# Forget-gate block of a four-layer model: convolution taps dealt out anew, accumulating transfers that read HBM, two tiles of an out-projection begun earlier

## The chip, the cores and the metric

The kernel is written in Bass for one NeuronCore of a Trainium2 chip. The metric is the device time of one execution in microseconds. The engines are named as the profile names them: PE (TensorE), DVE (VectorE), ACT (ScalarE), POOL (GpSimd), SP (SyncE, which only issues transfers here).

## What is computed

One sequence of 512 tokens, width 1024, goes through four residual mixers (A, B, C, A) and then a second block with sparse attention and a feed-forward part, which the change does not touch. All is float32. Cut to what matters:

```python
def conformer_conv_mixer(h, w_in, conv_w, conv_b, ln_g, ln_b, w_out):      # layers A, twice
    val, glu_gate, z = jnp.split(h @ w_in, 3, axis=-1)                      # 3 x 2048 channels
    u = causal_depthwise_conv(val * jax.nn.sigmoid(glu_gate), conv_w) + conv_b   # 31 taps
    u = jax.nn.silu(layer_norm(u, ln_g, ln_b))
    return (u * jax.nn.silu(z)) @ w_out

def forgetting_attention_mixer(h, w_in, f_bias, q_norm_g, k_norm_g, w_out): # layer B, 16 heads of 128
    q, k, v, z, f_logit = split(h @ w_in); q, k = rms_norm(q), rms_norm(k)
    logits = q.k / sqrt(128) + c[t] - c[s], causal;  o = softmax(logits) @ v
    return (o * jax.nn.silu(z)) @ w_out
```

## The kernel before

**Products.** A float32 product is made of three matmuls of rounded parts: high weight by high activation (`HH,WH`), high weight by low activation (`HL,WH`), low weight by high activation (`HH,WL`). Activations lie transposed: a tile is 128 channels by 512 tokens, 16 tiles in the inner width. Weights come in chunks of 1 MB, in the order of the list `specs`; SP loads each into one of two raw buffers `WR` (`load_chunk`). Each chunk has two halves of 128x1024. ACT rounds a half to `WH` (`split_hi`). The low part `WL = WR - WH` is made by POOL (`split_lo`) in one of two ways, chosen by `summed(i, n)`: by a POOL subtraction (`TENSOR_TENSOR WL<-WR,WH`), or ACT first writes `WL = -WR` rounded and POOL issues an accumulating transfer that adds the raw weights (`dma_add`, the rows `DMA WL<-WR`), 512 KB each.

**Layer A** (`layer_a_*`) runs in slots. Slots 0 to 15 each make one tile of gate and value on PE (`gemm_low_last` twice, 48 matmuls); ACT takes the sigmoid and DVE multiplies, which gives the convolution's input `U[slot]`. Slots 16 to 28 make one tile of z each (24 matmuls); three more z products come later (`Z_LATE`), two of them as cover for the layer norm's statistics. The 31-tap convolution of the 16 tiles is done beside it, in the order of a plan (`conv_plan`, which is host code): a tile of `CHAIN` is accumulated in a PSUM bank by DVE, one `SCALAR_TENSOR_TENSOR ps<-AR,VEC,ps` for each tap; a tile in `POOL_TAPS` has its first taps (30 is all) done by ACT, which writes the scaled product, and POOL, which adds it (`TENSOR_TENSOR AR<-AR`, with `SQ` or `DG` where the product lies there). A chain is begun by writing tap 30 into its bank: by ACT for the first three chains, and for the other nine (`PE_BEGINS`) by PE, which does taps 30 and 29 as float32 matmuls with a diagonal matrix that ACT makes (`DIAG`, in the tile HT). So the rows `ps<-AR,HT` of PE are these taps alone. When a tile is done PE turns it (four transposes, `ps<-ident,AR`) and DVE takes its moments (`BATCH_NORM_STATS2`). PE needs `U[s]` before it begins the gate of slot s+2 (the bank), and it turns the last tiles behind the z product of slot 29, in program order.

**Layer B** (`layer_b_*`) has a loop `for h in range(18)` in which head h's q and k are made, head h-1's scores, head h-2's weighting. At h = 3, 7 and 11 the values of the next four heads are made (`values_tensor`) from two chunks of kind "deep" (`V_CHUNK`). After the loop `project_tensor` multiplies the 16 tiles `BZ` with `b_w_out`, tile after tile into 8 banks. Six of these products (tiles 0 and 1 into banks 0 to 2) already stand in the loop at h = 16 and 17 (`early_tensor`), where PE waits for the last heads' softmax. The high and low parts of a tile are made by `part_scalar` on ACT and `part_low` on POOL or DVE.

Within an engine the order is the order in which the functions are called; engines meet only at semaphores (`wait_ge`).

## Time and profile before

| | |
|---|---|
| median of 3 runs | 2570.66 us (2569.61 to 2573.34) |
| the profiled execution | 2571.78 us, its span 2570.0 us |
| busy share of the span | PE 99%, PE weight loads 80%, DVE 57%, ACT 49%, POOL 59% |
| granted TensorE clock | 0.996 of full speed over the span |
| moved by transfers | 302.36 MB, 118 GB/s on average |
| layer A, first time | about 20 to 398 us of the span |
| layer B | about 398 to 970 us |
| layer A, second time | about 1410 to 1795 us |

Rows of a timeline or of groups give start, duration, engine, line, operation, `out<-in` by the program's names without buffer numbers, shapes, and in brackets the idle time before and what ended it. A line is that of the helper that records an operation, so rows are told apart by their tiles. Consecutive rows of one kind are merged (x15); their durations overlap, so the pitch is read from the starts.

### The profile page before, as it was taken

The numbers are of one execution on the slowest core, as the hardware profiler recorded it, in microseconds if no ns is written. First come the engines' busy times: TensorE is split into PE (matmuls) and PEld (weight loads), VectorE is DVE, ScalarE is ACT, GpSimd is POOL, SyncE is SP. The second block draws the span as 40 slices with busy tenths as digits, with TensorE's granted clock in tenths as the row PEclk, the third lists the DMA queues.
The fourth block names the chain that finished last, engine by engine and source line by source line (L and its number), as shares of the span: only waits on it lengthen the run. The fifth ranks groups of instructions, "written<-read, shape, count | busy, mean of one in ns | idle before, by whom it ended". The sixth has DMA issues, their size and how long they took to land.

```text
span 2570.0 us, 31678 instructions
## 1 busy us (share of the span) xinstructions
PE 2531.8 (99%) x11969; PEld 2043.8 (80%) x11969; DVE 1465.1 (57%) x2432; ACT 1258.7 (49%) x1972; POOL 1509.6 (59%) x994
## 2 busy tenths in 40 slices
PE   8999999999999999999999999999999999999998
PEld 6777787878888787888888877878877778788887
DVE  6999774155574605444441899977498753522202
ACT  5887644265676623222232688754245553422322
POOL 2999765444453555444455599956534547644653
PEclk9999999999999999999999999999999999999999
DMA  7775432255455222222222677442322142222221
GB/s 198 176 175 151 115 107 100 98 146 138 143 145 146 86 98 96 93 95 94 99 98 99 153 180 178 128 115 99 133 83 87 66 144 99 84 97 98 99 99 66
DMA packets 69715, 302.36 MB, mean 118 GB/s; under 512 B 7787, under 2 KB 8011, under 8 KB 55996
## 3 DMA queue, kind: packets, MB, share of 16 engines
q1 hardware_dynamic: 49308, 225.11, 25.8%
q0 software_dynamic: 20256, 75.23, 13.7%
q8 instruction: 95, 1.56, 0.2%
q14 instruction: 56, 0.46, 0.1%
HBM read 236.23 MB, written 5.89 MB: 94 GB/s over the span
## 4 chain that ended last, share of the span: by engine, by line
PE 87%; DVE 7%; ACT 2%; DMA 2%; issue 1%; POOL 1%; SPq 0%; DVEq 0%; POOLq 0%; ACTq 0%
PE ps L64 85%; PE ps L67 2%; DVE AR L81 2%; DVE HL L81 1%; DVE AR L73 1%; DMA WR<-in_weights 1%; DMA WL<-WR 1%; ACT AR L70 1%; DVE X L73 1%; POOL AR L73 0%; DVE ps L81 0%; ACT L70 0%; ACT WL L70 0%; ACT HH L70 0%; ACT HT L70 0%
## 5 line engine op out<-in xcount | busy, mean ns | idle before, releaser
L64 PE MATMUL ps<-HH,WH 128*128 128x512 f32 x3080 | 1220.1, 396 | 4.3 <-ACT HH L70 1.2
L64 PE MATMUL ps<-HL,WH 128*128 128x512 f32 x3080 | 1193.8, 390 | 1.3 <-DVE HL L81 1.3
L73 POOL TENSOR_TENSOR WL<-WR,WH 128x1024 fp32r<-128x1024 f32 (+1 forms) x294 | 737.5, 2528 | 648.8 <-ACT WH L70 648.7
L64 PE MATMUL ps<-HH,WL 128*128 128x512 f32 x3080 | 1094.8, 390 | 3.3 <-DMA WL<-WR 3.3
L64 PEld LDWEIGHTS ps<-HH,WH 128*128 128x128 f32 x3080 | 579.2, 188 | 145.7 <-issue 12.8
L64 PEld LDWEIGHTS ps<-HL,WH 128*128 128x128 f32 x3080 | 579.5, 188 | 123.9 <-issue 4.3
L64 PEld LDWEIGHTS ps<-HH,WL 128*128 128x128 f32 x3080 | 578.1, 188 | 125.1 <-DMA WL<-WR 4.2
L70 ACT ACTIVATE WH<-WR 128x1024 fp32r<-128x1024 f32 (+1 forms) x405 | 410.6, 1047 | 492.3 <-PE ps L64 452.5
L81 DVE SCALAR_TENSOR_TENSOR ps<-AR,VEC,ps 128x512 f32<-128x512 f32 x654 | 454.6, 752 | 17.7 <-ACT ps L70 10.7
L73 POOL TENSOR_TENSOR AR<-AR 128x512 f32<-128x512 f32 x200 | 301.8, 1785 | 18.1 <-ACT AR L70 10.8
L70 ACT ACTIVATE AR<-ps 128x512 f32<-128x512 f32 (+3 forms) x265 | 132.1, 522 | 275.0 <-PE ps L64 178.7
L115 POOL DMA_DIRECT2D WL<-WR x111 | 125.7, 1132 | 205.1 <-ACT WL L70 205.1
L73 DVE TENSOR_TENSOR AR<-AR 128x512 f32<-128x512 f32 (+1 forms) x161 | 187.9, 1196 | 39.4 <-ACT AR L70 37.7
L73 DVE TENSOR_TENSOR HL<-AR,HH 128x512 fp32r<-128x512 f32 x57 | 76.2, 1347 | 197.4 <-ACT HH L70 192.5
L73 DVE TENSOR_TENSOR AR<-ps,HT 128x512 f32<-128x512 f32 (+1 forms) x70 | 47.7, 687 | 244.6 <-PE ps L64 224.5
L64 PE MATMUL ps<-AR 128*64 128x128 f32 (+17 forms) x1378 | 173.6, 330 | 8.9 <-DVE AR L81 6.0
L70 ACT ACTIVATE AR<-AR,VEC 128x512 f32<-128x512 f32 x224 | 153.8, 729 | 36.9 <-DVE AR L73 30.9
L64 PEld LDWEIGHTS ps<-AR 128*128 128x128 f32 (+5 forms) x1378 | 120.5, 168 | 56.9 <-issue 37.6
L70 ACT ACTIVATE AR<-AR 128x512 f32<-128x512 f32 (+3 forms) x72 | 41.0, 588 | 199.5 <-DVE AR L73 193.1
L73 POOL TENSOR_TENSOR AR<-AR,SQ 128x512 f32<-128x512 f32 x80 | 129.1, 1822 | 1.6 <-ACT SQ L70 0.3
L73 DVE TENSOR_TENSOR AR<-AR,HT 128x512 f32<-128x512 f32 x48 | 70.2, 1462 | 101.2 <-ACT AR L70 100.6
L73 DVE TENSOR_TENSOR X<-X,ps 128x512 f32<-128x512 f32 x48 | 32.4, 681 | 148.5 <-PE ps L64 148.2
(183 smaller groups left out, 2190.9 us busy)
## 6 DMA issues: line engine op xcount, KB each, us to landing
WR<-in_weights SPq DMA_DIRECT2D x106, 1024.0 KB, 4.8
WR<-in_weights SPq DMA_DIRECT2D x194, 512.0 KB, 4.6
WL<-WR POOLq DMA_DIRECT2D x111, 512.0 KB, 5.4
AR<-negc_rows POOLq DMA_DIRECT2D x16, 640.0 KB, 4.4
gate_rows<-WR SPq DMA_DIRECT2D x14, 256.0 KB, 2.0
AR<-gate_rows SPq DMA_DIRECT2D x14, 256.0 KB, 4.1
AR<-in_x SPq DMA_DIRECT2D x2, 1024.0 KB, 5.9
AR<-bias_by_distance POOLq DMA_DIRECT2D x1, 2048.0 KB, 8.5
```

Of the source, the lines that this page charges most:

```text
L64: return Op(None if self.e is None else self.e.matmul(o, l, r, start=first, stop=last, skip_group_check=True))
L67: return Op(None if self.e is None else self.e.transpose(o, i, identity))
L70: return Op(None if self.e is None else self.e.activation(o, i, f, **kw))
L73: return Op(None if self.e is None else self.e.tensor_tensor(o, a, b, op))
L81: return Op(None if self.e is None else self.e.scalar_tensor_tensor(o, a, s, b, op0, op1))
L115: return Op(None if self.e is None else self.e.dma_start(o, i, accum_op=ALU.add))
```

## The change

1. `summed` now also holds for both halves of the three later pairs of value chunks (12 halves), and for the second halves of the z chunks of both layers A (8 each): these low parts are made by a second ACT copy and an accumulating transfer, no longer by a POOL subtraction.
2. Every accumulating transfer reads the weights from HBM (`in_weights`), no longer from `WR`, and SP loads the next chunk into `WR` as soon as ACT has read it, without waiting for the transfer's landing.
3. PE does no taps: all 12 chains are begun by ACT. `POOL_TAPS` names other tiles: four whole ones, and 8, 10 and 18 taps of tiles 0, 1 and 15 (before: four whole ones and 24 taps of tile 12). DVE has 324 taps a layer (before 327), POOL 156 additions (before 144). The plan deals 14 or 15 taps to a slot (before 15) and begins POOL's share at slot 1 (before: slot 3). In slot 0 ACT begins the first chain ahead of the copies of the next chunk.
4. In layer B, the 18 matmuls of tiles 2 and 3 into banks 0 to 2 stand in the loop at h = 16 and 17; POOL makes both parts of these tiles; the chunk with their weights is split earlier; the first four tiles of the projection go through banks 4 to 7 and then 3.

```diff
-            return i == 0 and n == 1 or i in HEAD_CHUNK[1:] or any(f < i < f + KE + (KE // 2 if n == 0 else 0) or i == f + KE + KE // 2 + 1 for f in FIRST_A)
+            return i == 0 and n == 1 or i in HEAD_CHUNK[1:] or any(i - v in (0, 1) for v in V_CHUNK[1:]) or any(f < i < f + KE + KE // 2 or i == f + KE + KE // 2 + 1 for f in FIRST_A)
...
-                    wait_low(sp, before[-1], n)
+                    if summed(before[-1], n):
+                        sp.wait_ge(w_hi, before[-1], n, "low")
+                    else:
+                        sp.wait_ge(w_lo, before[-1], n)
...
                         pool.wait_ge(w_hi, i, n, "low")
-                        if two_runs(i):
-                            l, r = (t.rearrange("p k c -> p (k c)") for t in (l, r))
-                        pool.dma_add(l, r).then_inc(w_sum[i % 2][n], i, by=16)
+                        if two_runs(i) or specs[i][0] == "deep":
+                            l = l.rearrange("p k c -> p (k c)")
+                        pool.dma_add(l, weights[i][:, n * 1024:(n + 1) * 1024]).then_inc(w_sum[i % 2][n], i, by=16)
...
-            return p_lov if k % 2 and (p, k) != (1, 1) else p_lop
+            return p_lov if k % 2 and (p, k) not in ((1, 1), (1, 3)) else p_lop
...
+        def part_gpsimd(pool, k):
+
+            pool.wait_ge(b_o, k)
+            pool.wait_ge(b_p, 15, 1)
+            pool.copy(hs(HH, k), BZ[k]).then_inc(p_hi_pool, 1, k)
+            part_low(pool, 1, k, BZ[k])
+
+        def early_high_tensor(pe, k, *some):
+
+            wh = halves(WH, FIRST_C - 7)[k % 2]
+            pe.wait_ge(w_hi, FIRST_C - 7, k % 2)
+            pe.wait_ge(low_part(1, k), 1, k)
+            for n in some:
+                pe.mm(banks[n][:, :], wh[:, n * P:(n + 1) * P], hs(HH, k), False, False)
+                pe.mm(banks[n][:, :], wh[:, n * P:(n + 1) * P], hs(HL, k), False, False)
+
+        def early_low_tensor(pe, k, *some):
+
+            wait_low(pe, FIRST_C - 7, k % 2)
+            for n in some:
+                pe.mm(banks[n][:, :], halves(WL, FIRST_C - 7)[k % 2][:, n * P:(n + 1) * P], hs(HH, k), False, False)
...
-                for n in range(EARLY if p == 1 and k < 2 else 0, 8):
+                for n in (4, 5, 6, 7, 3) if p == 1 and k < 4 else range(8):
...
-        POOL_TAPS = {2: PAD, 4: PAD, 7: PAD, 10: PAD, 12: 24}
+        POOL_TAPS = {0: 8, 1: 10, 3: PAD, 7: PAD, 8: PAD, 12: PAD, 15: 18}
         CHAIN = [i for i in range(KE) if POOL_TAPS.get(i, 0) < PAD]
-        PE_BEGINS = CHAIN[3:]
-        LAST_TAP = {i: PAD - 2 if i in PE_BEGINS else PAD - 1 for i in CHAIN}
-        BY_PE = [(i, k) for i in PE_BEGINS for k in (PAD, PAD - 1)]
...
+        SHARED = [i for i in POOLED if POOL_TAPS[i] < PAD]
...
-            taps = {i: list(range(POOL_TAPS.get(i, 0), LAST_TAP[i] + 1)) for i in CHAIN}
+            taps = {i: list(range(POOL_TAPS.get(i, 0), PAD)) for i in CHAIN}
...
-                room = PAD * KE if rest else (15) if slot < KE else (7)
+                room = PAD * KE if rest else 14 + slot % 2 if slot < KE else 7 + (slot % 3 == 0)
...
-                room = PAD * KE if rest else (8) if slot < KE else (3 + slot % 2)
+                room = PAD * KE if rest else 8 - (slot % 4 == 3) if slot < KE else 4 - (slot % 4 == 3)
...
-                for i in PLAN[slot]["begin"]:
-                    if i in PE_BEGINS:
-                        pe.wait_ge(a_u, j, i)
-                        wait_chain_bank(pe, j, i)
-                        for k in (PAD, PAD - 1):
-                            pe.wait_ge(a_diag, j, i, k)
-                            pe.mm(chain_bank(i)[:, :], DIAG[BY_PE.index((i, k)) % 5], U[i][:, k:k + T], k == PAD,
-                                  k < PAD).then_inc(a_init_p, j, i, k)
...
-            act.wait_ge(a_tap, j, i, LAST_TAP[i])
-            o = REST if i in POOL_TAPS else U[i][:, PAD:]
+            act.wait_ge(a_tap, j, i, PAD - 1)
+            if i in SHARED and i != SHARED[0]:
+                wait_conv(act, j, SHARED[SHARED.index(i) - 1])
+            o = REST if i in SHARED else U[i][:, PAD:]
...
-                n = CHAIN.index(i)
-                if i not in PE_BEGINS:
-                    act.wait_ge(a_u, j, i)
-                    wait_chain_bank(act, j, i)
-                    act.act(chain_bank(i)[:, :], U[i][:, PAD:], ACT.Copy, scale=conv_w(j, PAD, i)).then_inc(a_init_a, j, i)
-                if n + 1 < len(CHAIN) and CHAIN[n + 1] in PE_BEGINS:
-                    diagonals_scalar(act, j, CHAIN[n + 1])
+                act.wait_ge(a_u, j, i)
+                wait_chain_bank(act, j, i)
+                act.act(chain_bank(i)[:, :], U[i][:, PAD:], ACT.Copy, scale=conv_w(j, PAD, i)).then_inc(a_init, j, i)
...
-                    split_hi(act, c0 + slot + 1, (0, 1) if slot == 0 else (1,))
+                    if slot != 1:
+                        split_hi(act, c0 + slot + 1, (0, 1) if slot == 0 else (1,))
                     starts_scalar(act, j, PLAN[slot])
                     products_scalar(act, j, n[:len(n) // 2])
+                    if slot == 1:
+                        split_hi(act, c0 + slot + 1, (1,))
                     act.wait_ge(a_gate, j, slot)
                     if slot >= 2:
                         act.wait_ge(a_u, j, slot - 2)
                     act.act(SIG[slot % 2], banks[2 * slot % 3][:, :], ACT.Sigmoid).then_inc(a_sig, j, slot)
                     act.wait_ge(taps_landed)
+                    if slot == 0:
+                        begins_scalar(act, j, PLAN[slot])
                     split_hi(act, c0 + slot + 2, (0,))
-                    begins_scalar(act, j, PLAN[slot])
+                    if slot > 1:
+                        begins_scalar(act, j, PLAN[slot])
                     products_scalar(act, j, n[len(n) // 2:])
+                    if slot == 1:
+                        begins_scalar(act, j, PLAN[slot])
...
-                    split_lo(pool, c0 + slot + 1, (0, 1) if slot == 0 else (1,))
+                    if slot != 1:
+                        split_lo(pool, c0 + slot + 1, (0, 1) if slot == 0 else (1,))
                     if j == 0 and slot == 0:
                         pads()
                     conv_gpsimd(pool, j, n[:len(n) // 2])
+                    if slot == 1:
+                        split_lo(pool, c0 + slot + 1, (1,))
...
                     early_tensor(pe, (1, 2))
+                    early_low_tensor(pe, 2, 0, 1, 2)
                 if h >= 2:
                     turn_tensor(pe, h - 2, 0)
                     turn_tensor(pe, h - 2, 1)
+                if h == 17:
+                    early_low_tensor(pe, 3, 0, 1, 2)
                 if h < 16:
                     head_part_tensor(pe, h, 1)
                 if h == 16:
...
                     weigh_tensor(pe, h - 2, 2)
                 if h == 16:
                     early_tensor(pe, (0, 2))
+                    early_high_tensor(pe, 2, 0, 1, 2)
+                    early_high_tensor(pe, 3, 0, 1, 2)
...
+                if h == 16:
+                    split_hi(act, FIRST_C - 7)
...
             forget_rows_gpsimd(pool, 15)
+            part_gpsimd(pool, 2)
             causal_gpsimd(pool, 15)
-            parts_gpsimd(pool, 1, FIRST_C - 8, BZ, lambda e, k: e.wait_ge(b_o, k), (2, 4))
+            part_gpsimd(pool, 3)
+            pool.wait_ge(b_nrm, 15, 1, 4)
+            split_lo(pool, FIRST_C - 7)
+            parts_gpsimd(pool, 1, FIRST_C - 8, BZ, lambda e, k: e.wait_ge(b_o, k), (4,))```

Three places show how instructions move. On PE, at the end of slot 6 of the first layer A (`HL`, `HH`, `WH`, `WL` are the parts named above, `ident,AR` the turning of a done tile):

```order
 L64 MATMUL ps<-HL,WH 128x512
 L64 MATMUL ps<-HH,WL 128x512 x8
-L64 MATMUL ps<-AR,HT 128x512 x2
 L67 MATMUL ps<-ident,AR 128x128 x4
 L64 MATMUL ps<-HH,WH 128x512
```

The two taps between the slots are gone; the same stands at eight more places in each layer A.

On POOL, from one head's forget-gate rows (`AR<-negc_rows`) to the next, at h = 3, where the first half of the next value weights is split, and on into h = 4. Before:

```order
L118 DMA AR<-negc_rows 128x1280
L73 TENSOR_TENSOR WL<-WR,WH 128x1024 x2
L90 AFFINE_SELECT AR<-AR 128x2x128
L90 AFFINE_SELECT AR<-AR 128x256
L73 TENSOR_TENSOR SQ<-AR 128x512
L73 TENSOR_TENSOR MR<-SQ,MR 128x512
L73 TENSOR_TENSOR SQ<-AR 128x512
L73 TENSOR_TENSOR MR<-SQ,MR 128x512
L118 DMA AR<-negc_rows 128x1280
L73 TENSOR_TENSOR WL<-WR,WH 128x1024 x2
L115 DMA WL<-WR 128x1024 x4
```

Now:

```order
L118 DMA AR<-negc_rows 128x1280
L115 DMA WL<-in_weights 128x1024 x2
L90 AFFINE_SELECT AR<-AR 128x2x128
L90 AFFINE_SELECT AR<-AR 128x256
L73 TENSOR_TENSOR SQ<-AR 128x512
L73 TENSOR_TENSOR MR<-SQ,MR 128x512
L73 TENSOR_TENSOR SQ<-AR 128x512
L73 TENSOR_TENSOR MR<-SQ,MR 128x512
L118 DMA AR<-negc_rows 128x1280
L115 DMA WL<-in_weights 128x1024 x6
```

Four POOL subtractions of 128x1024 have become transfers.

On PE, at h = 17 (the product of tile 1 into bank 2, then the turning and weighting of head 15):

```order
-L64 MATMUL ps<-HH,WL 128x512
-L67 MATMUL ps<-ident,AR 128x128 x6
+L64 MATMUL ps<-HH,WL 128x512 x4
+L67 MATMUL ps<-ident,AR 128x128 x3
+L64 MATMUL ps<-HH,WL 128x512 x3
+L67 MATMUL ps<-ident,AR 128x128 x3
 L64 MATMUL ps<-AR 128x128
 L67 MATMUL ps<-ident,AR 128x128 x4
 L64 MATMUL ps<-AR 128x128 x9
```

Six matmuls with low weights now stand among the turnings; the twelve with high weights stand one place earlier, at h = 16, right ahead of head 15's scores.

At the same place in the program on POOL, behind the last forget-gate rows, now (before, the two casts to HH and the two subtractions behind them were not there, and the selects followed at once):

```order
L118 DMA AR<-negc_rows 128x1280
L84 CAST HH<-AR 128x512
L73 TENSOR_TENSOR HL<-AR,HH 128x512
L90 AFFINE_SELECT AR<-AR 128x2x128
L90 AFFINE_SELECT AR<-AR 128x256
L84 CAST HH<-AR 128x512
L73 TENSOR_TENSOR HL<-AR,HH 128x512
L73 TENSOR_TENSOR WL<-WR,WH 128x1024 x2
```

So the parts of tiles 2 and 3 stand around the causal selects, and the split of their weights follows.

## Rows read from the trace of the kernel before

**Rows 1.** The page: span and busy time.

```profile
span 2570.0 us, 31678 instructions
PE 2531.8 (99%) x11969; PEld 2043.8 (80%) x11969; DVE 1465.1 (57%) x2432; ACT 1258.7 (49%) x1972; POOL 1509.6 (59%) x994
```

**Rows 2.** Two of PE's waits, whole span: us in total, times, longest.

```profile
PE ps L64 <- DVE AR L81: 6.0, 5, 2.1
PE ps L64 <- DMA WL<-WR: 3.3, 1, 3.3
```

**Rows 3.** PE's timeline between slots 8 and 9.

```profile
139.19 1.88 PE L64 MATMUL ps<-AR,HT 128*128 128x512 f32 x4
...
141.14 0.40 PE L64 MATMUL ps<-HL,WH 128*128 128x512 f32 x1
141.38 0.39 PE L64 MATMUL ps<-HH,WH 128*128 128x512 f32 x1
```

**Rows 4.** Busy PE, PEld, DVE, ACT, POOL in slots 8 to 14; clock, DMA share, GB/s.

```profile
120.00:200.00 80.00, 80.00 (x348) 63.45 (x347) 79.41 (x133) 69.57 (x105) 79.76 (x70) 1.00 0.79 181
```

**Rows 5.** DVE's timeline, first layer A.

```profile
30.26 0.69 DVE L73 TENSOR_TENSOR AR<-ps,AR 128x512 f32<-128x512 f32 x1 [1.32 <-POOL AR L87]
39.45 11.84 DVE L81 SCALAR_TENSOR_TENSOR ps<-AR,VEC,ps 128x512 f32<-128x512 f32 x15 [8.50 <-ACT ps L70]
...
73.07 11.83 DVE L81 SCALAR_TENSOR_TENSOR ps<-AR,VEC,ps 128x512 f32<-128x512 f32 x15
...
145.88 9.96 DVE L81 SCALAR_TENSOR_TENSOR ps<-AR,VEC,ps 128x512 f32<-128x512 f32 x15
...
292.43 0.89 DVE L97 BATCH_NORM_STATS2 ST<-ps 128x6 f32<-128x128 f32 x4 [1.09 <-PE ps L67]
298.33 2.48 DVE L97 BATCH_NORM_STATS2 ST<-ps 128x6 f32<-128x128 f32 x12 [5.01 <-PE ps L67]
```

**Rows 6.** PE's timeline: the last turnings of layer A, then its wait for the statistics.

```profile
297.70 1.47 PE L67 MATMUL ps<-ident,AR 128*128 128x128 f32 x12
...
305.21 1.13 PE L64 MATMUL ps<-DG,ones 128*128 128x512 f32 x2 [0.57 <-DVE DG L73]
```

**Rows 7.** POOL's timeline in slots 5 and 6, first layer A.

```profile
91.05 0.86 POOL L115 DMA_DIRECT2D WL<-WR  x1
91.65 2.80 POOL L73 TENSOR_TENSOR AR<-AR 128x512 f32<-128x512 f32 x2
94.13 2.79 POOL L73 TENSOR_TENSOR AR<-AR,SQ 128x512 f32<-128x512 f32 x2
96.61 1.13 POOL L115 DMA_DIRECT2D WL<-WR  x1
```

**Rows 8.** Transfers from 120 to 200 us: packets, MB, share of 16 engines; landing.

```profile
q0 software_dynamic: 1935, 7.07, 45.4%
q1 hardware_dynamic: 2016, 7.34, 32.9%
...
WL<-WR POOLq DMA_DIRECT2D x14, 512.0 KB, 7.6
```

**Rows 9.** DVE, POOL and PE at h = 3 of layer B.

```profile
574.98 2.77 DVE L81 SCALAR_TENSOR_TENSOR AR<-AR 128x512 f32<-128x512 f32 x1
577.68 2.88 DVE L73 TENSOR_TENSOR AR<-AR 128x512 f32<-128x512 f32 x1
...
574.39 5.61 POOL L73 TENSOR_TENSOR WL<-WR,WH 128x1024 fp32r<-128x1024 f32 x2 [5.91 <-ACT WH L70]
...
583.00 0.89 PE L64 MATMUL ps<-AR 128*128 128x128 f32 x4 [0.98 <-DVE AR L81]
```

**Rows 10.** PE at the end of layer B.

```profile
874.78 5.29 PE L64 MATMUL ps<-AR 128*128 128x128 f32 x16 [2.05 <-DVE AR L81]
...
881.26 1.31 PE L67 MATMUL ps<-ident,AR 128*128 128x128 f32 x6 [0.47 <-DVE AR L77]
...
886.02 0.50 PE L64 MATMUL ps<-HH,WH 128*128 128x512 f32 x1 [0.78 <-DVE AR L73]
```

More of the change, by code:

```diff
@@ L706, in parts_scalar @@
             for c in range(1, TILES[p] // 2 + 1):
-                split_hi(act, first + c)
+                if p != 1 or c > 1:
+                    split_hi(act, first + c)
                 part(2 * c + 4)
@@ L720, in parts_gpsimd @@
             for c in range(1, TILES[p] // 2 + 1):
-                split_lo(pool, first + c)
+                if p != 1 or c > 1:
+                    split_lo(pool, first + c)
                 low(2 * c + 4)
         def part_low(eng, p, k, src):
-            eng.wait_ge(p_hi, p, k)
+            eng.wait_ge(p_hi_pool if p == 1 and k in (2, 3) else p_hi, p, k)
             eng.tt(hs(HL, k % 8), src, hs(HH, k % 8), ALU.subtract).then_inc(low_part(p, k), p, k)
@@ L825, in build_program @@
         a_sig, a_u, a_zs = sig("a_sig"), sig("a_u"), sig("a_zs")
-        a_diag, a_init_p, a_init_a, a_tap, a_ev = (sig(n) for n in ("a_diag", "a_init_p", "a_init_a", "a_tap", "a_ev"))
+        a_init, a_tap, a_ev = (sig(n) for n in ("a_init", "a_tap", "a_ev"))
         a_prod, a_add, a_turn, a_mom = sig("a_prod"), sig("a_add"), sig("a_turn"), sig("a_mom")
@@ L838, in build_program @@
         REST = DGS[1]
-        DIAG = [HT[:, i * P:(i + 1) * P] for i in range(5)]
         MV, MRS = ST[:, 384:392], ST[:, 392:396]
         BY = MV.rearrange("p (b s) -> p s b", s=2)
-        POOL_TAPS = {2: PAD, 4: PAD, 7: PAD, 10: PAD, 12: 24}
+        POOL_TAPS = {0: 8, 1: 10, 3: PAD, 7: PAD, 8: PAD, 12: PAD, 15: 18}
         CHAIN = [i for i in range(KE) if POOL_TAPS.get(i, 0) < PAD]
-        PE_BEGINS = CHAIN[3:]
-        LAST_TAP = {i: PAD - 2 if i in PE_BEGINS else PAD - 1 for i in CHAIN}
-        BY_PE = [(i, k) for i in PE_BEGINS for k in (PAD, PAD - 1)]
         POOLED = sorted(POOL_TAPS)
+        SHARED = [i for i in POOLED if POOL_TAPS[i] < PAD]
         Z_LATE = 3
         def conv_plan():
-            taps = {i: list(range(POOL_TAPS.get(i, 0), LAST_TAP[i] + 1)) for i in CHAIN}
+            taps = {i: list(range(POOL_TAPS.get(i, 0), PAD)) for i in CHAIN}
             adds = {i: list(range(PAD)) if POOL_TAPS[i] == PAD else list(range(1, POOL_TAPS[i])) + [PAD] for i in POOLED}
@@ L1141, in layer_a_vector @@
             scaled_vector(dve, 3 * j, 3 * j + 1, vec["norm_mix_2" if j else "b_norm"])
-        def diagonals_scalar(act, j, i):
-            for k in (PAD, PAD - 1):
-                n = BY_PE.index((i, k))
-                if n >= 5:
-                    act.wait_ge(a_init_p, j, *BY_PE[n - 5])
-                act.act(DIAG[n % 5], ident[:, :], ACT.Copy, scale=conv_w(j, k, i)).then_inc(a_diag, j, i, k)
         def evacuate_scalar(act, j, i):
-            act.wait_ge(a_tap, j, i, LAST_TAP[i])
-            o = REST if i in POOL_TAPS else U[i][:, PAD:]
+            act.wait_ge(a_tap, j, i, PAD - 1)
+            if i in SHARED and i != SHARED[0]:
+                wait_conv(act, j, SHARED[SHARED.index(i) - 1])
+            o = REST if i in SHARED else U[i][:, PAD:]
             act.act(o, chain_bank(i)[:, :], ACT.Identity, bias=a_vec("a_conv_b", j, i)).then_inc(a_ev, j, i)
@@ L1639, in layer_b_vector @@
                             b_var, h, half)
-            for k in range(3, KE, 2):
+            for k in range(5, KE, 2):
                 dve.wait_ge(b_o, k)
```

11 lines of the change are left out of this document (4 added, 7 removed).

## Prediction

> **What bounds the kernel now.** I read the page first: PE is busy 2531.8 of 2570.0 us [rows 1], so only two things can shorten the run, fewer matmuls or shorter waits of PE, and every other edit counts by what it does to one of them. The waits of PE are next. They are few; two of them lie where the change works, the one for DVE (6.0 us in five times, 2.1 the longest, so about 0.98 each for the other four) and the one for an accumulating transfer (3.3 us, once) [rows 2]. Then I read slots 8 to 14 of layer A, because there the other engines have no room to spare: in 80 us DVE is busy 79.4, POOL 79.8, ACT 69.6, and the DMA share is 0.79 [rows 4]. The reader is to see that PE is the bound by a hair. What shortens PE's slot must find the four others short enough too.
>
> **PE's taps.** Between slots 8 and 9 two float32 taps begin at 139.19. The next product's second matmul begins at 141.14 and its third 0.24 later. Without the taps the first would have stood at 139.19 and the second 0.23 later, at 139.42, so a pair costs 1.72 us, the change of kind of matmul included [rows 3]. There are nine pairs in a layer A and two such layers: 18 x 1.72 = **31.0 us**. All of it is PE's own time, since PE did not wait there.
>
> **Can the others follow?** A gate-and-value slot is then 48 matmuls of 0.2275 us (eight rows of three kinds keep that pitch; 0.24 in [rows 3]) = 10.9 us, and 0.5 more where a tile is turned (twelve transposes take 1.47 [rows 6]): 11.1 on average, where it was 12.4.
> DVE: fifteen taps span 9.96 us when two chains alternate, 11.83 when each tap needs the one before [rows 5], which is 0.66 and 0.79 a tap (last duration taken off, divided by 14). Counted in the plan, 84 taps a layer now follow on their own chain (113 before), and there are 324 (327). That is 324 x 0.66 + 84 x 0.13 = 224.8 us against 230.5, 5.7 less. With the multiplications (0.6 each) a slot's 14.5 alternating taps and 0.85 of moments, where a tile is turned, come to 10.2 or 11.0: enough. What counts is the end. Before, DVE stood idle 1.09 + 5.01 us [rows 5] for PE's last turnings at 297.70 [rows 6]. These come 15.5 us (taps) and in the first layer A 3.3 us (the wait, below) earlier. DVE has its 6.1 us, the 5.7 us, and in the first layer 7.7 us because ACT now begins the first chain as soon as its tile exists (DVE waited 8.50 us for that [rows 5], and 0.8 must stay). First layer: 6.1 + 5.7 + 7.7 - 15.5 - 3.3 = 0.7 us to spare. Second: 6.1 + 5.7 - 15.5 = -3.7, less what DVE now idles inside the slots. I take 1.0 us of waiting in the second layer, bounds 0 and 3.7, and none in the first. The last turned tile is now one that POOL shares, so 1.25 us of addition come behind DVE's last tap; I count them in the bounds.
> POOL: four additions from 91.65 to 96.61 are 1.24 each, the issue of a transfer takes 0.6 (91.05 to 91.65) [rows 7]. A slot has 7.75 additions and two issues: 10.8 of 11.1 us. While POOL works on one tile alone (slots 4 to 8) an addition waits for the one before; at the 0.13 more that such a tap costs DVE (an estimate) that is 11.9 us a slot, so it falls behind by 3 to 5 us. Seven product buffers hold that much, and it begins two slots earlier than before. In the z slots it gains: eight subtractions of 2.4 to 2.8 us [rows 9] become issues of 0.6.
> ACT: 69.57 of 80 us is 10.8 a slot of 12.4 [rows 4]; diagonals go, beginnings come, products are 7.75 instead of 8: about 10.6 of 11.1.
> DMA: 0.79 x 12.4 = 9.8 us a slot, of which the accumulating transfers take 45.4/78.3, 5.7 us [rows 8], if reading HBM costs them what reading SBUF did. That is 88% of the new slot. SP now loads a chunk about one landing (7.6 us [rows 8]) earlier, which is slack for ACT's copy and for the transfer behind it.
>
> **The wait of 3.3 us** [rows 2] is that for the low weights of slot 6: issued by POOL behind late additions, and landing beside the next load. The plan now leaves slot 3 almost free of additions and the load comes earlier. I take all 3.3 as gone; bounds 0 and 3.3. Against it stand about 0.5 us at the start, where two loads now run beside the first three accumulating transfers. The wait of 0.57 before the spread of the statistics [rows 6] goes in both layers, since two of the last three tiles' moments are taken earlier: 1.1. **Layers A: 31.0 + 3.3 + 1.1 - 0.5 - 1.0 = 33.9 us.**
>
> **Value chunks.** At h = 3 POOL's two subtractions run 574.39 to 580.0; beside them two DVE operations with two SBUF inputs take 2.77 and 2.88 us where 0.69 is usual, and PE waits 0.98 at 583.00 [rows 9]. The same stands at h = 7, 11 and 15. With the transfers the first three go, 2.9 us; at h = 15 the chunk of the out-projection is still split by POOL. What comes: ACT makes a second copy of each half, and the transfers wait for it. The second chunk's are then issued at about 589 and 591, and with 5.4 to 7.6 us to land [rows 8] the last one lands at 596.5 to 598.5, while PE needs it at 597.1, after 48 matmuls from 586.1. I take 0.4 us of new waiting each time. **1.7 us.** The other value subtractions were hidden; at no cost now either.
>
> **The end of layer B.** 18 matmuls (4.1 us) leave the projection. Twelve of them, 2.7 us, go in front of the scores that PE begins at 874.78 after waiting 2.05: filled, with 0.7 too much. Six (1.4 us) go where PE waited 0.47 at 881.26. The wait of 0.78 at 886.02 for the last head's result goes, because bank 3 now comes last [rows 10]. So of 4.1 us moved, 0.7 + 0.9 lengthen the loop, and 0.8 is won: 3.3. POOL's cast and subtraction for tile 3 now fall beside DVE's norms of the last head, on which the scores depend. In [rows 9] a DVE operation that met POOL ended with it, so up to the length of both (2.3 us, estimated as half of 2.8 and a cast of 0.9) is at stake; a subtraction that starts between two operations costs nothing. I take 1.0, of which 0.7 is already covered by the twelve matmuls: **3.0 us**, bounds 1.0 and 4.0.
> The Trainium skill speaks against this step (SBUF — State Buffer, Who interferes with whom): a DVE instruction with two SBUF inputs and a GpSimd instruction that reads SBUF exclude each other for the whole instruction. [Rows 9] agree with it. By that rule taken at its worst the full 2.3 us would be lost and the sum below would be 1.3 us less; by the rows taken as above it stays.
>
> **Sum.** 33.9 + 1.7 + 3.0 = 38.6 us. Against the profiled execution (its span and 1.8 us around it, 2571.8) that is 2533.2; that execution lies 1.1 above the median, so the median should be **2532 us**. With every loss that I took at nought (0.5, 1.0, 1.2, 0.3) it is 2529, with the other bound at layer B's end 2528. With the lower bounds (3.3 not won, 3.7 + 1.2 at the turnings, 2.0 at the end) it is 2541.
>
> **Rivals.**
> *The others set the pace.* [Rows 4] speak for it: nothing has more than a tenth to spare. If a slot ends up at 11.7 us instead of 11.1, because POOL's additions run back to back or a landing comes late, sixteen slots cost 0.6 x 16 x 2 = 19 us, and PE would wait for `AR` from DVE or for `WL`. Half of that is as likely. Time 2539 to 2552. Against it: each engine's own sum comes out below 11.1, and only waits in a circle would lengthen it.
> *Accumulating from HBM is slower* (the other side). No row shows such a transfer. The nearest are the plain loads from HBM, 32.9/7.34 against 45.4/7.07 of share for each MB [rows 8]: HBM as a source is not the slow part there, so I take the price of the present transfers. If it were more, DMA would be the bound in layers A: 1.3 us a slot is free, and the gain of 38.6 over 32 slots is another 1.2, so from 2.5 us on top of 5.7, 1.44 times the present price, the kernel is slower than before. At twice the price a slot takes 9.8 + 5.7 = 15.5 us, 4.4 x 32 = 141 us more than forecast: 2673.
> *The taps go but the chain's end does not move.* If DVE's work does not start earlier in the first layer, because ACT comes late to the first chain, 7.0 us of waiting stand at its turnings, and in the second the full 3.7 + 1.2: 2532 + 7.0 + 3.9 = 2543.
> *It does less than it says:* gains of the value chunks and the end are eaten by the last landing and by POOL's parts, 4.7 us less: 2537.
>
> **How the numbers follow.** The likeliest case has 0.55 and lies at 2527 to 2535; the fourth rival 0.08. The pace 0.17 and the chain's end 0.07: 2539 to 2552. HBM slower 0.07: mostly above 2576. No measurable change, if it is only somewhat slower, 0.03; below 2527 0.03. A measurement of this kernel tells about 0.2%, 5 us, from no change. Faster 0.90, same 0.03, slower 0.07. The range of eight in ten is 2526 to 2548.
>
> **What would show it.** No rows `ps<-AR,HT` on PE; slots of 10.9 to 11.4 us; DVE's first tap near 32; no wait of PE for `WL`, and below 2 us in all for DVE in layers A; the DVE operations of 2.8 us only at h = 15; PE's wait of 2.05 gone. I am wrong if PE shows waits for `WL<-in_weights` or `AR` in many slots, if the transfers' landing is far above 7.6 us, or if POOL's casts take more than 1 us each and hold up the scores.

## The result, and the profile after

| | before | after |
|---|---|---|
| median | 2570.27 us (2569.61 to 2573.34, 4 runs) | 2551.78 us (2550.79 to 2553.33, 4 runs) |
| profiled span | 2570.0 us | 2550.3 us |
| ratio | | 0.9928, 95% interval 0.9915 to 0.994 |

The change makes the kernel 18.5 us faster. The forecast was 2532, with a range of 2526 to 2548. The sign was right, the size was not: 18.5 us came where 38.6 were added up.

The page of the changed kernel, which answers to [rows 1]:

```profile
span 2550.3 us, 31613 instructions
PE 2502.8 (98%) x11897; PEld 2031.7 (80%) x11897; DVE 1445.8 (57%) x2425; ACT 1300.2 (51%) x2004; POOL 1498.0 (59%) x1021
```

PE is busy 29.0 us less, but its share fell from 99 to 98%, because it now waits more. PE's waits of the changed kernel (total, times, longest), beside [rows 2]:

```profile
PE ps L64 <- DMA WL<-in_weights: 14.7, 6, 4.0
...
PE ps L64 <- DVE DG L73: 4.5, 4, 2.0
PE ps L67 <- POOL AR L73: 1.8, 3, 1.0
...
PE ps L64 <- DVE AR L81: 1.2, 2, 1.0
```

The waits for `AR` went as forecast (6.0 to 1.2), and in layer B DVE operations of 2.8 us stand only at h = 15 now. The wait for an accumulating transfer, of which the forecast said that none would be left, is 14.7 us in six times: 4.0 at the start, 3.0, 2.8 and 3.1 at h = 3, 7 and 11, and two of 0.9 in the second layer A.

To see where the time goes, each instruction of PE in one trace was paired with the same one in the other, and its start before was subtracted from its start after. The difference changes at few places. (The two profiled executions lie 19.7 us apart, the medians 18.5.)

| place | forecast | measured |
|---|---|---|
| first layer A, from 0 to the spread of the statistics (305.21 [rows 6] to 291.40) | -18.9 | -13.8 |
| value chunks at h = 3, 7, 11 | -1.7 | +10.6 (3.6, 3.4, 3.6) |
| end of layer B | -3.0 | -4.8 |
| second layer A | -15.0 | -13.1 |
| second block | 0 | +1.4 |
| sum | -38.6 | -19.7 |

Two thirds of the miss (12.3 of 18.9 us) are the value chunks. PE's timeline of the changed kernel at h = 3:

```profile
574.23 0.47 PE L64 MATMUL ps<-WH,HH 128*128 128x512 f32 x1 [2.99 <-DMA WL<-in_weights]
574.54 0.40 PE L64 MATMUL ps<-WL,HH 128*128 128x512 f32 x1
...
575.72 0.63 PE L64 MATMUL ps<-WH,HH 128*128 128x512 f32 x1
576.15 0.63 PE L64 MATMUL ps<-WL,HH 128*128 128x512 f32 x1
...
579.11 0.40 PE L64 MATMUL ps<-WH,HL 128*128 128x512 f32 x1
```

It waits 2.99 us for the low weights of the first value chunk. Then, from 575.72 to 579.11, eight matmuls start 0.42 us apart instead of 0.23. The stretches of the same place (PE, PEld, DVE, ACT, POOL, then the granted clock, DMA share, GB/s) say why:

```profile
571.00:574.20 3.20, 0.24 (x3) 0.05 (x1) 0.78 (x3) 3.08 (x5) 0.67 (x2) 1.00 0.92 256
574.20:575.70 1.50, 1.47 (x6) 1.24 (x7) 0.00 (x0) 1.50 (x2) 0.80 (x1) 0.98 0.37 140
575.70:579.10 3.40, 3.40 (x9) 2.63 (x8) 0.00 (x0) 0.02 (x1) 0.86 (x1) 0.51 0.95 176
579.10:583.00 3.90, 3.90 (x19) 3.21 (x18) 0.00 (x0) 0.00 (x0) 0.00 (x0) 1.00 0.90 209
```

Behind a wait of 3 us the granted clock is 0.51 for 3.4 us, 1.2 instead of 2.4 GHz, and the eight matmuls cost another 1.6 us. So this wait of PE costs more than its length: 2.99 + 1.6, less the wait of 0.98 for DVE that is gone, are the 3.6 us of the table. The Trainium skill (TensorE: Matmul & The Clock Gate, What's actually happening) says that TensorE's clock is halved once the engine has been idle; these rows agree. Not every wait is followed by it: the last section has the count.

Why was that transfer late? The issues at h = 3 and how long they took to land (min/median/max), changed kernel:

```profile
L115 POOL DMA_DIRECT2D WL<-in_weights x4: 855/859/866, 561.7 to 576.0; - x4
...
DMA to landing us min/median/max: 6.3/9.2/10.7
```

The late one was issued at 563.61 and landed at 574.10, 10.5 us. At 563.38 and 563.76, so at the same time, SP issued the loads of the next chunk, both halves, because it no longer waits for the landing. The same stands at the start: half 1 of the first chunk, issued at 22.43, took 9.7 us beside the four loads issued from 22.20 to 26.34 (before 5.4).

In slots 8 to 14 of layer A, beside [rows 4] and [rows 8]:

```profile
120.00:200.00 80.00, 80.00 (x362) 66.23 (x361) 80.00 (x134) 72.09 (x103) 79.37 (x69) 1.00 0.83 182
```

```profile
q0 software_dynamic: 1980, 7.19, 50.8%
q1 hardware_dynamic: 1991, 7.30, 31.6%
...
WL<-in_weights POOLq DMA_DIRECT2D x14, 512.0 KB, 8.0
```

For each MB the accumulating transfers now take 50.8/7.19 against 45.4/7.07 of share, 1.10 times as much. That is far from the 1.44 of the rival, and DMA is not the bound. But PE, DVE and POOL are all full, as they nearly were before (80.00, 79.41 and 79.76 of 80).

At the end of layer B, beside [rows 10], the filled wait:

```profile
872.99 3.61 PE L64 MATMUL ps<-AR 128*128 128x128 f32 x16 [0.26 <-DVE AR L81]
```

Sixteen matmuls of the scores take 3.61 us where they took 5.29. Before, they followed a wait of 2.05 us, at a granted clock of 0.76 and then 0.50 in the two 2 us stretches from 875.

The 1.4 us in the second block lie in a part that the change does not touch. DVE of the changed kernel, then of the kernel before, then POOL of the changed kernel:

```profile
1861.45 2.17 DVE L77 TENSOR_SCALAR AR<-AR 128x512 f32<-128x512 f32 x1 [0.44 <-ACT AR L70]
```

```profile
1882.57 0.48 DVE L77 TENSOR_SCALAR AR<-AR 128x512 f32<-128x512 f32 x1 [0.44 <-ACT AR L70]
```

```profile
1861.44 0.93 POOL L118 DMA_DIRECT2D AR<-bias_by_distance  x1 [0.60 <-PE ps L64]
1862.37 0.97 POOL L87 MEMSET AR<- 128x1024 f32 x1
```

POOL's issue now begins 0.01 us ahead of DVE's operation (0.38 us behind it before, at 1882.95), and DVE's 0.48 us become 2.17, to 0.28 us past the end of POOL's memset. PE then waits 1.16 us at 1867.87. All 17 traces fall into the same two groups: where the issue begins up to 0.01 us ahead of DVE's operation (13 kernels), that takes 2.17 or 2.18 us; where it begins 0.38 us behind (before, e6, e7, e13), 0.48 or 0.49.

### The profile page after: what moved, and what is told of

Read it like the earlier page. It is cut to its first block, busy times and chain, and to the rows that moved or that the text cites. A ratio compares the mean times of both kernels' runs of the same rounds, so it can differ in the third digit from the quotient of the medians.

```text
span 2550.3 us, 31613 instructions
## 1 busy us (share of the span) xinstructions
PE 2502.8 (98%) x11897; PEld 2031.7 (80%) x11897; DVE 1445.8 (57%) x2425; ACT 1300.2 (51%) x2004; POOL 1498.0 (59%) x1021
## 4 chain that ended last, share of the span: by engine, by line
PE 73%; POOL 9%; DVE 9%; issue 4%; ACT 3%; DMA 2%; DVEq 0%; POOLq 0%; SPq 0%; ACTq 0%
PE ps L64 71%; POOL AR L73 7%; DVE ps L81 3%; DMA WL<-in_weights 2%; PE ps L67 2%; DVE AR L81 1%; POOL WL L115 1%; DVE HL L81 1%; ACT AR L70 1%; DVE AR L73 1%; DVE X L73 1%; ACT WL L70 0%; DVE AR L77 0%; ACT L70 0%; ACT WH L70 0%
## 5 line engine op out<-in xcount | busy, mean ns | idle before, releaser
L64 PE MATMUL ps<-HH,WH 128*128 128x512 f32 x3080 | 1214.3, 395 | 3.2 <-ACT HH L70 1.2
L64 PE MATMUL ps<-HL,WH 128*128 128x512 f32 x3080 | 1193.0, 390 | 1.3 <-DVE HL L81 1.3
L64 PE MATMUL ps<-HH,WL 128*128 128x512 f32 x3080 | 1095.4, 390 | 5.9 <-DMA WL<-in_weights 5.8
L73 POOL TENSOR_TENSOR WL<-WR,WH 128x1024 fp32r<-128x1024 f32 (+1 forms) x266 | 662.6, 2514 | 635.9 <-ACT WH L70 633.9
L64 PEld LDWEIGHTS ps<-HH,WH 128*128 128x128 f32 x3080 | 579.0, 188 | 140.9 <-issue 10.7
L64 PEld LDWEIGHTS ps<-HH,WL 128*128 128x128 f32 x3080 | 578.8, 188 | 128.3 <-DMA WL<-in_weights 7.4
L64 PEld LDWEIGHTS ps<-HL,WH 128*128 128x128 f32 x3080 | 579.2, 188 | 121.3 <-DVE HL L81 2.5
L70 ACT ACTIVATE WH<-WR 128x1024 fp32r<-128x1024 f32 (+1 forms) x405 | 410.9, 1046 | 450.2 <-PE ps L64 450.2
L81 DVE SCALAR_TENSOR_TENSOR ps<-AR,VEC,ps 128x512 f32<-128x512 f32 x648 | 446.2, 750 | 7.1 <-ACT ps L70 1.6
L73 POOL TENSOR_TENSOR AR<-AR 128x512 f32<-128x512 f32 x210 | 323.3, 1808 | 10.7 <-DVE AR L73 1.9
L115 POOL DMA_DIRECT2D WL<-in_weights x139 | 159.6, 1148 | 232.6 <-ACT WL L70 228.6
L70 ACT ACTIVATE AR<-ps 128x512 f32<-128x512 f32 (+3 forms) x265 | 131.8, 521 | 241.1 <-PE ps L64 142.2
L73 DVE TENSOR_TENSOR AR<-AR 128x512 f32<-128x512 f32 (+1 forms) x161 | 181.8, 1157 | 39.4 <-ACT AR L70 37.8
L70 ACT ACTIVATE AR<-AR,VEC 128x512 f32<-128x512 f32 x238 | 164.4, 729 | 45.7 <-DVE AR L73 31.3
L73 DVE TENSOR_TENSOR AR<-ps,HT 128x512 f32<-128x512 f32 (+1 forms) x70 | 47.7, 687 | 244.6 <-PE ps L64 224.5
L73 DVE TENSOR_TENSOR HL<-AR,HH 128x512 fp32r<-128x512 f32 x56 | 71.1, 1279 | 197.3 <-ACT HH L70 192.4
L64 PE MATMUL ps<-AR 128*64 128x128 f32 (+17 forms) x1378 | 171.1, 329 | 5.3 <-ACT AR L70 3.6
L64 PEld LDWEIGHTS ps<-AR 128*128 128x128 f32 (+5 forms) x1378 | 119.6, 167 | 51.8 <-issue 36.7
L73 POOL TENSOR_TENSOR AR<-AR,SQ 128x512 f32<-128x512 f32 x88 | 145.6, 1863 | 2.2
L70 ACT ACTIVATE WL<-WR 128x1024 fp32r<-128x1024 f32 x139 | 145.3, 1046 | 0.0
L70 ACT ACTIVATE AR<-AR 128x512 f32<-128x512 f32 (+3 forms) x72 | 41.0, 588 | 199.3 <-DVE AR L73 192.9
L73 DVE TENSOR_TENSOR AR<-AR,HT 128x512 f32<-128x512 f32 x48 | 70.2, 1462 | 101.1 <-ACT AR L70 100.6
## 6 DMA issues: line engine op xcount, KB each, us to landing
WR<-in_weights SPq DMA_DIRECT2D x194, 512.0 KB, 4.9
WL<-in_weights POOLq DMA_DIRECT2D x139, 512.0 KB, 7.8
```

The source lines that it names most:

```text
L64: return Op(None if self.e is None else self.e.matmul(o, l, r, start=first, stop=last, skip_group_check=True))
L70: return Op(None if self.e is None else self.e.activation(o, i, f, **kw))
L73: return Op(None if self.e is None else self.e.tensor_tensor(o, a, b, op))
L81: return Op(None if self.e is None else self.e.scalar_tensor_tensor(o, a, s, b, op0, op1))
L115: return Op(None if self.e is None else self.e.dma_start(o, i, accum_op=ALU.add))
```

## The experiments

Each was timed beside the kernel before (whose median was 2569.8 to 2570.7), and ratios are to it, with 95% intervals. Two theories for the late landings: A, the place (a load that now runs beside a transfer), and B, the source (reading HBM itself).

**Source and order apart.**

```diff
# e1: the changed kernel, with this in load_chunk
-                    if summed(before[-1], n):
-                        sp.wait_ge(w_hi, before[-1], n, "low")
-                    else:
-                        sp.wait_ge(w_lo, before[-1], n)
+                    wait_low(sp, before[-1], n)
# e2: and this in split_lo
-                        pool.dma_add(l, weights[i][:, n * 1024:(n + 1) * 1024])
+                        pool.dma_add(l, r)
```

> The changed kernel, but SP again loads the next chunk only when the accumulating transfers of the chunk before it have landed; they still read HBM. Theory A (a load that runs beside a transfer makes it land late): at the start PE's wait of 4.02 us for low weights and the half-speed matmuls behind it go, 6.2 us; the two waits of 0.9 us in the second layer A go; the landing median of all transfers falls from 7.8 to about 5.5 us. Against that the second value chunk is now loaded after the first one's landing, some 5 us later, and PE waits up to 5 us for it at h = 3, 7 and 11, so the sum may be anything from 2540 to 2552. Theory B (reading HBM is what makes the transfers slow): the median stays above 7 us, PE still waits 2 us or more at the start, and the time is 2550 or more.

> As the run before (SP waits for the landings), and the accumulating transfers read WR in SBUF again; with this all of part 2 is undone. Theory A: the time is that of the run before within 3 us, and the landing median differs by less than 0.5 us. Theory B: transfers land 1 us or more sooner than in the run before, their share of DMA time for each MB is about a tenth less, and the time is at least 5 us below it.

e1: 2570.86 us, 1.0001 (0.999 to 1.0012). e2: 2543.3 us, 0.9893 (0.9876 to 0.991). With the order the same, the source alone is worth 27.6 us; with the source the same (HBM), giving up the early load costs 19.1. The first is more than either theory had allowed, and e1 is far above theory A's 2540 to 2552. e2, with all of part 2 undone, is 8.5 us faster than the changed kernel. PE's waits of e1 and of e2:

```profile
PE ps L64 <- DMA WL<-in_weights: 24.8, 21, 2.8
```

```profile
PE ps L64 <- DMA WL<-WR: 9.3, 11, 2.2
```

And the four transfers at h = 3, e1 and then e2:

```profile
L115 POOL DMA_DIRECT2D WL<-in_weights x4: 857/859/868, 574.1 to 588.4; - x4
...
DMA to landing us min/median/max: 6.2/7.3/8.5
```

```profile
L115 POOL DMA_DIRECT2D WL<-WR x4: 852/853/862, 564.5 to 578.8; - x4
...
DMA to landing us min/median/max: 4.5/5.0/5.4
```

So both theories hold a part. The one late transfer, half 1 of the first value chunk, takes 5.4 us from `WR`, 6.8 from HBM, and 10.5 from HBM beside the load. Over the whole run the medians are 5.8 (e2), 6.8 (e1) and 7.8 (changed). Theory B's forecast for e2 (1 us sooner, at least 5 us in time) came true, its forecast of 7 or more for e1's median nearly, its 2 us of waiting at the start not; theory A's for the start came true (wait 0.4 instead of 4.0), its forecast that e1 and e2 are equal did not. In e1, SP waits for landings that come 1 us later, and PE waits 17 times, 17.9 us, in the two layers A. The likely reason is a circle, in which a late landing delays the next load and with it the next transfer; no run isolates it. Where time goes between e2 and the changed kernel: e2 gains 14.6 us at the values and 6.2 at the start, and loses 9.9 in the slots of the first layer A and 3.4 in the second. Of the 14.6 at the values the order alone (changed to e1) gives 3.5 and the source alone (e1 to e2) 11.1: in e1 the first value chunk is in time, but the second, loaded later, lands 8.5 us after its issue, and at h = 3 PE waits 2.5 us for it.

**The start alone.** The landing is waited for ahead of chunks 2 and 3 only (`if summed(before[-1], n) and i not in (2, 3)`, else `wait_low`).

> The changed kernel, but SP waits for the landings ahead of the loads of chunks 2 and 3 alone. Theory A: PE's wait of 4.02 us for low weights at the start is below 0.5 us and the matmuls behind it run at full speed, so everything behind them comes 5.7 to 6.2 us earlier: 2546. Theory B (half 1 of the first chunk takes the median landing of 7.8 us, whatever else is on its way): it lands near 30.2 us, PE still waits 2 us, and the time is 2549.

2552.22 us, 0.9927 (0.9913 to 0.9942), the time of the changed kernel. The wait of 4.0 us is gone, but the 6 us were given back in slots 2 to 15: a wait of 1.8 us for low weights at 52.75 (the clock stays at 1.00 behind it), smaller ones, and turnings that still wait for POOL. At the statistics PE is 0.7 us earlier than in the changed kernel. The expectation (2546) was wrong: the start is not what makes layer A late.

**The values.**

```diff
# e5a, e5b: values_tensor, for g > 0 and part in (0,) or (0, 1)
+                    if g and part in LATE_LOW and tb in (2, 0):
+                        tokens_high(pe, c, part, tb, banks[tb][:, :], 1)
+                        if tb == 0:
+                            for t in (2, 0):
+                                tokens_low(pe, c, part, t, banks[t][:, :], 1).then_inc(b_v, g, part, t)
# e3: summed
-any(i - v in (0, 1) for v in V_CHUNK[1:])
+any(i - v == 1 for v in V_CHUNK[1:])
```

> The changed kernel, but for the first value chunk at h = 3, 7 and 11 PE does the products with high weights of two token blocks first (16 matmuls, 3.7 us) and only then those with low weights. No transfer is moved. Theory A: PE no longer waits 2.8 to 3.1 us there and does not run at half speed behind it, 4.5 us each; but the second chunk landed at 586.71 at h = 3 and is now needed at about 582.3, so PE waits for it instead, 4 us and again about 1.5 us of half speed: 2549 to 2555 in all. Rival: the second chunk's transfers are set by PE's progress and land earlier too; then no wait follows and the time is 2551.8 - 3 x 4.5 = 2538.

> The changed kernel, but the first value chunk at h = 3, 7 and 11 is split by POOL's subtraction again; the second stays a transfer. If only the first chunk's landing matters, 3 x 4.5 us go: 2538. If the second chunk's landing (586.71 at h = 3, where PE would now need it at 582.3) was merely hidden behind the first wait, PE waits for it 3 to 5 us each time and runs at half speed behind: 2550 to 2560, as in the run with the low products last.

> The changed kernel, with the low products of two token blocks behind their high ones for both value chunks at h = 3, 7 and 11; no transfer is moved. In the run with the first chunk alone so treated PE then waited 4.6 to 5.5 us for the second. The second chunk now gets 3.7 us more: waits of 1 to 2 us, of which those below 1.8 us were followed by no half-speed matmuls in the runs so far: 2541 to 2546. If the clock's fall is of no account, only the wait itself is saved and it is 2548 or more.

e5a: 2559.66 us, 0.9951 (0.9936 to 0.9965). e3: 2562.1 us, 0.9968 (0.9956 to 0.998). e5b: 2539.31 us, 0.9881 (0.9866 to 0.9896). In e5a and e3 the wait only moved to the second chunk and became longer: 5.5, 4.6 and 4.8 us in e5a, 3.8, 4.4 and 3.8 in e3, with half speed behind five of the six. The second chunk's landing had been covered by the wait for the first. Both kernels came out above their expected ranges, and the rival of e5a (2538) is out. With both chunks' low products 3.7 us later (e5b) one wait of 0.9 us and two below 0.5 are left, and 12.5 us are won without a transfer being moved, more than expected (2541 to 2546). That is also more than the 8.9 us of waits: the clock's part is real.

**The parts alone.**

> The kernel before with part 4 alone (tiles 2 and 3 of the out-projection at h = 16 and 17). Forecast in the prediction: 3.0 us less, 2567.3. The trace of the changed kernel has 4.8 us between the last heads and the projection, because the wait of 2.05 us that half-speed matmuls followed is filled: by that 2565.5.

> The kernel before with part 3 alone (the taps dealt out anew), so transfers read WR, SP waits for them, and POOL subtracts the second halves of z. Prediction's terms for it: 31.0 for the taps, and of the 3.3 and 1.1 us of waits at most 4.4: 2535 to 2540 if nothing but PE's taps counts. If the slots are then bounded by the chain load, copy, transfer, landing, as the run with source WR shows (10 us more in the first layer A than with the early load), the time is 2549 to 2553.

> The kernel before with parts 1 and 2 alone: every accumulating transfer reads HBM, SP loads early, value chunks and second halves of z are transfers, PE keeps its taps. With slots of 12.4 us the landings have more room, so the start costs 6.2 us and the values cost 10.6, as in the changed kernel, and the wait of 3.3 us with its 2.5 us of half speed may go (5.8): 2570.7 + 11 = 2581 (2576 to 2584). If the value waits came only from slots made short by part 3, they are not here and it is 2565 to 2571.

e6 (part 4): 2564.98 us, 0.9978 (0.9969 to 0.9988). In its trace the end of layer B gives 4.8 us, as in the changed kernel. e7 (part 3): 2573.86 us, 1.0011 (1.0001 to 1.002), above both of its expected ranges. e9 (parts 1 and 2): 2584.79 us, 1.0056 (1.0041 to 1.0071), a little above its range; its values cost 10.8 us although PE keeps its taps, so those waits do not come from slots made short. So alone the three give -5.7, +3.2 and +14.3, together +11.8; made at once they give -18.5. Taking the 31 us of taps off PE is worth nothing alone. PE's timeline of e7 at the last turnings of the first layer A, beside [rows 6]:

```profile
294.32 1.97 PE L67 MATMUL ps<-ident,AR 128*128 128x128 f32 x8 [5.60 <-POOL AR L73]
297.85 1.12 PE L67 MATMUL ps<-ident,AR 128*128 128x128 f32 x4 [1.55 <-POOL AR L73]
```

POOL comes 7.2 us late, and `WL` is waited for 17 times, 14.7 us. What e7 lacks is the second halves of z as transfers, and the early loads. Of what works in layers A e2 lacks only the early loads, and its last turnings wait 0.7 us for POOL in each layer.

**HBM only where it pays, and then z back.**

```diff
# e10
+        def from_hbm(i):
+            return any(f < i < f + 2 * KE for f in FIRST_A) and i > 1
...
-                    if summed(before[-1], n):
+                    if summed(before[-1], n) and from_hbm(before[-1]):
                         sp.wait_ge(w_hi, before[-1], n, "low")
                     else:
-                        sp.wait_ge(w_lo, before[-1], n)
+                        wait_low(sp, before[-1], n)
...
+                        source = weights[i][:, n * 1024:(n + 1) * 1024] if from_hbm(i) else r
# e13: e10 with the old clause for z in summed; e15: e10 with i > 3 in from_hbm
-f < i < f + KE + KE // 2 or
+f < i < f + KE + (KE // 2 if n == 0 else 0) or
```

> The changed kernel, but transfers read HBM, and SP loads without waiting for their landing, only for chunks 2 to 31 of each layer A; at the start and in layer B they read WR and SP waits for them. If the waits at the values (3 x 3.0 us and 3 x 1.5 us of half-speed matmuls behind them) come from source and order there, they go as in the run with source WR, where the time between 487 and 790 us was 14.6 us less: 2551.8 - 14.6 = 2537. The start adds nothing, since the run with the start alone mended gave its 3.1 to 6.2 us back within the slots. If instead the early load of layer A's chunks was of no use and the slots gained for another reason, this kernel does not beat the run with source WR throughout: 2543 or more.

> The best kernel so far (HBM and the early loads in layers A alone, 2536.5) with the 16 second halves of z in the two layers A subtracted by POOL again. If POOL's time in the z slots is what lets the convolution end early enough, each layer A shows PE waiting several us for POOL at its last turnings, as in the run with the taps alone (5.6 + 1.6 us): 2546 to 2555. If the taps' gain there was blocked by the landings alone, which this kernel keeps as they are, nothing changes: 2536 to 2539.

> As the best kernel so far, but in the first layer A chunks 2 and 3 read WR too, with SP waiting for their landing. There PE waited 1.87 us at 52.3 for low weights issued at 44.25 that took 8.0 us. If the source makes the difference there it takes about 7 us and the wait is below 1 us; but the chunk behind is then loaded after the landing, which costs again. Within 2 us of 2536.5 either way.

e10: 2536.46 us, 0.987 (0.9855 to 0.9884), 34 us below the kernel before and 15 below the changed one, the fastest of those that leave nothing out, and as expected (2537). PE's waits for transfers that read HBM are then

```profile
PE ps L64 <- DMA WL<-in_weights: 5.2, 7, 1.9
```

and at the values there is none. Against e2 it gains 5.2 us in the first layer A and 3.5 in the second: that is what the early load, with HBM as its price, is worth there. e13: 2558.32 us, 0.9953 (0.9937 to 0.997): taking the 16 halves of z back to POOL costs 22 us, more than expected (2546 to 2555), and PE's waits of e13 show how:

```profile
PE ps L67 <- POOL AR L73: 12.5, 4, 4.7
PE ps L64 <- DMA WL<-in_weights: 12.2, 10, 2.3
```

So part 1's z halves carry the taps. The prediction had booked them as a line in POOL's balance; they decide whether most of the 31 us arrive. e15: 2539.75 us, 0.9882 (0.9867 to 0.9897): 3.3 us above e10, outside the 2 us that were expected, so no gain.

**What sets the pace of layer A.** On the base of e10, one resource at a time is lightened by leaving work out.

```diff
# e16, DVE's taps; e17, POOL's additions (k in (3, 12, 20, 24)) likewise; e18, transfers of 512 columns
+                    m = T // 2 if k in (12, 20, 24) else T
+                    dve.stt(b[:, 0:m], U[i][:, k:k + m], conv_w(j, k, i), b[:, 0:m], ALU.mult, ALU.add)
```

> The best kernel (HBM source in layers A alone, 2536.5) with less work for DVE: three of the 31 taps of each of the 12 chains act on 256 of 512 tokens, so part of the convolution is left out, some 36 x 0.33 = 12 us of DVE in each layer A. If DVE sets the pace there, most of PE's waits in the first layer A go (1.9 us with half speed behind it, 1.3 in three small ones, 1.0 and 0.9 at the end, some 6 us): 2526 to 2531. If not, it stays within 2 us of 2536.5.

> The same base with less work for POOL: 20 of its 156 additions in each layer A act on 256 of 512 tokens (part of the convolution is left out), 20 x 0.6 = 12 us of POOL. If POOL sets the pace, through late issues of transfers, the small waits for low weights and the wait of 1.0 us for POOL at the last turnings go: 2527 to 2532. If not, within 2 us of 2536.5.

> The same base with shorter transfers: in layers A each accumulating transfer adds only 512 of 1024 columns, so half of those low weights are wrong and a quarter of the traffic there is left out. If landing time sets the pace, all waits of PE for WL in layers A go (about 5 us with half speed in the first layer A and 1.8 in the second): 2528 to 2532. If an engine sets it, the wait moves to the turnings and it is within 2 us of 2536.5.

e16: 2534.44 us (0.9864, 0.9849 to 0.9878). e17: 2531.49 us (0.985, 0.9836 to 0.9865). e18: 2538.15 us (0.9878, 0.9861 to 0.9894). The edits lightened less than planned: over both layers A DVE is busy 14 us less in e16 and POOL 16 us less in e17, where 24 were meant. The times are 2.0 and 5.0 us below e10, and with half of each transfer 1.7 above it. Of these only POOL's is clear of the spread of the runs (e10's lie from 2535.2 to 2538.6). POOL is the nearest to a bound, none of the three is the bound alone, and none came within its first range except POOL at its edge.

## Why the prediction missed

**PE's taps, right.** No row `ps<-AR,HT` is left, and where pairs stood, at 103.8, 116.5, 140.5 and 153.2 us of the trace before for instance, PE's starts move forward by 1.8 us each. By DVE's multiplications `AR<-ps,AR`, one in each slot, slots 5 to 15 now last 10.9 and 11.0 us on average in the two layers (forecast 11.1). Before, they lasted 11.8 and not 12.4, so the prediction's sums for each slot of ACT (10.8) and DMA (9.8) were 5% too high; no conclusion hangs on it. **The wait of 3.3 us, right, and more:** it is gone, and with it the half speed behind it (1.9 us by the starts of PE's matmuls), which I had not priced.

**The values, wrong: the step that failed.** "The other value subtractions were hidden; at no cost now either" looked only at the last half of the second chunk, with 5.4 to 7.6 us to land. There no wait came, where I had booked 0.4 us each time. The first chunk's half 1, which I had booked at nothing, took 10.5 us and is needed at 571.2: 3.0 us of waiting at h = 3, and 1.6 of half speed. Behind the price of a transfer stands "HBM as a source is not the slow part there, so I take the price of the present transfers". The engine time for each MB is 1.10 times the old, and I had set the alarm at 1.44, as if only a full DMA could hurt. What hurts is the latency: 1.4 us of that landing are the source (6.8 against 5.4), 3.7 the load that now runs beside it. Undoing only the order (e1) or hiding only the first chunk (e5a, e3) moves the wait to the second chunk; undoing source and order there (e2, e10), or giving both chunks' low products 3.7 us more (e5b), removes it. The early load, which I booked as "slack for ACT's copy and for the transfer behind it", is worth that in layers A (e10 gains 8.7 us there against e2, in which it is missing) and costs time in layer B.

**The start, 0.5 us forecast:** 6.2 us at slot 2, and DVE's first tap comes at 37.6 us instead of near 32 (32.0 in e10, without the late start). But e4 shows that it is nearly all given back by the end of the layer. **Layers A, 33.9 forecast, 26.9 measured.** "Against it: each engine's own sum comes out below 11.1, and only waits in a circle would lengthen it" was too kind: DVE and POOL were full in [rows 4], and are now (80.0 and 79.4 of 80). PE waits for POOL at the turnings (1.2 and 0.6 us), for low weights 0.9 us twice in the second layer, and for the statistics 0.86 and 1.25 us where I had counted 0.57 as gone. The rival "the others set the pace" happened at a small size, and its 2539 to 2552 holds the measured time by luck: two thirds of the miss are the values, of which it says nothing. Of the 5.1 us in the first layer A no single cause was shown: the best kernel, without the late start, still has 3.8 of them, and e16 to e18 give back 2.0, 5.0 and nothing over both layers.

**The end of layer B, mis-sized for the better:** 4.8 instead of 3.0. The term missed the clock: with the wait of 2.05 us filled, the scores run at full speed, 1.7 us. POOL's casts did not hold up DVE: PE waits 0.26 us for the scores. **The second block:** the prediction has no term for the 1.4 us. They depend on which of two operations begins first; e6, e7 and e13, where DVE's does, do not have them.

## What to carry to other kernels

Price a transfer by its landing at the moment of its use, with what will be in flight beside it, not by its share of the queue: between e2 and e1 the queue's time for each MB is 6% more (48.1/14.93 against 47.4/15.59 of share from 100 to 270 us), and the kernel 27.6 us slower. A wait of PE of 3 us cost half as much again here, because the clock fell behind it; a wait can be filled with products whose operands are there (e5b, part 4), and that pays twice. Here time taken off the bounding engine arrived only when the engine beside it, POOL, was relieved too (e7 and e13 against e10): test parts in pairs, not alone.

## What the runs showed of the hardware

- An accumulating transfer of 512 KB lands in 4.4 us at best when it reads SBUF (before) and 5.3 when it reads HBM (changed), medians with the same order 5.8 (e2) and 6.8 (e1). Half 1 of the first value chunk at h = 3 took 5.4 (e2), 6.8 (e1), and 10.5 with two loads of 512 KB beside it (changed); half 1 of the very first chunk 5.4, 6.1 and 9.7.
- The clock after a wait, in all 17 traces: 20 of 22 waits of PE for low weights of 2.8 to 5.5 us were followed by half speed, which cost 1.4 to 2.7 us more. Of 17 of 1.8 to 2.6 us five were (1.7 us each), and none of 48 of 0.6 to 1.6 us. The length of a wait does not settle it: 3.79 us in e3 had full speed behind it, 1.82 us in e1 half speed.
- A POOL issue and memset that began 0.01 us ahead of a DVE operation stretched it from 0.48 to 2.17 us, in 13 of 13 kernels. The Trainium skill (SBUF — State Buffer, Who interferes with whom) has the port pair that DVE and GpSimd share as an exclusive lock; that DVE ended 0.28 us behind the memset fits it, but no run tests which of the two POOL operations holds DVE up.
